# Two-part group norm, with the first slab of the output projection made inside the end of a recurrence

## The diff under test

Group norm is made for tokens 0 to 255 while chunks 4 to 7 run, and for the other 320 after chunk 7. The four attention tiles of the mix are split inside the recurrence as well (their tiles no longer share memory with the values that the last chunks read), and both halves of the first output slab (`first_slab(0, t)` and `first_slab(1, t)`) are placed by hand between these steps, instead of by `products`. POOL takes the bonus addition and the low part of the first token part, and the split of the second slab is moved up into the recurrence's own program. The square-root table load moves to the end of the first pair's group. Cut to its core (blank lines and renamed semaphores left out):

```diff
             def tensor(pe):
-                for g in range(n):
+                for g in range(1 if ahead else 0, n):
                     products(pe, st, 0, g, 16, 4 * (g % 2), 0, hhi, hlo, first["ready"] if first and g == 0 else None)
...
-            r = Region(R)
-            ysq, yg = ([r.take(x, [128, T]) for _ in range(4)] for x in ("y_sq", "y_gated"))
-            warm = r.take("warm", [128, 1])
+            ysq, yg = ([at(x, [128, T], F32, RZ + 4 * T * (row + c)) for c in range(4)] for x, row in (("y_sq", ROW_K), ("y_gated", ROW_B)))
+            warm = at("warm", [128, 1], F32, G2)
             r = Region(slots_at + 4 * SLAB)
             gs = [at("gate", [128, T], F32, RZ + 4 * T * 12)] + [r.take("gate", [128, T]) for _ in range(3)]
             assert r.at <= WHI0
-            r = Region(RZ)
-            mhi, mlo = r.take("mix_hi", [128, KT, T], F32R), r.take("mix_lo", [128, KT, T], F32R)
-            gnorm = at("group_norm", [NH, T], F32, R2)
+            mhi, mlo = at("mix_hi", [128, KT, T], F32R, RZ), at("mix_lo", [128, KT, T], F32R, RZ + 4 * T * ROW_A)
+            gnorm = at("group_norm", [NH, T], F32, RZ + 4 * T * 13)
+            PARTS = (slice(0, 256), slice(256, T))
+            WIDTH = (256, T - 256)
...
                 sp.wait_ge(bg_ready, 4)
-                sp.wait_ge(yg_ready, 4)
+                sp.wait_ge(yg_ready, 8)
...
+                def center(part):
+                    for c in G4:
+                        pe.matmul(ps[:, 4 + c, 0:WIDTH[part]], cmat[:, :], zz[:, ROW_V + c, PARTS[part]], start=True, stop=True).then_inc(yc_ps, 1)
+                def head_sums(part):
+                    for c in G4:
+                        pe.wait_ge(yc_sb, 4 * part + c + 1)
+                        last = pe.matmul(ps[0:NH, 3, 0:WIDTH[part]], hsum[:, c, :], ysq[c][:, PARTS[part]], start=(c == 0), stop=(c == 3))
+                    last.then_inc(gv_ps, 1)
+                def spread(part, c, bank):
+                    pe.matmul(ps[:, bank, 0:WIDTH[part]], hback[:, c, :], gnorm[:, PARTS[part]], start=True, stop=True).then_inc(gb_ps, 1)
+                def first_slab(j, t):
+                    g = st_out["base"]
+                    c0 = t * 256 + 128 * j
+                    for n, (w, x) in enumerate(((whi, mhi), (whi, mlo), (wlo, mhi))):
+                        for half in range(2):
+                            last = pe.matmul(ps[:, 2 * j + half, 0:HT], w[g % 2][:, c0:c0 + 128], x[:, t, half * HT:(half + 1) * HT],
+                                             start=(t == 0 and n == 0), stop=(t == KT - 1 and n == 2))
+                    return last
                 sample()
                 for us in PAIRS:
                     for u in us:
@@ -2657,46 +2689,62 @@
                         solve_rest(u)
                     for u in us:
                         transfer(u)
-                    for n in range(2 * us[0], 2 * us[0] + 4):
-                        chunk(n)
-
+                    if us[0] == 0:
+                        for n in range(4):
+                            chunk(n)
+                chunk(4)
+                pe.wait_ge(xm_sb, 4)
+                pe.wait_ge(n2_sb, 4)
+                pe.wait_ge(c_sb, 4)
+                pe.wait_ge(y_sb, 4)
+                center(0)
+                chunk(5)
+                head_sums(0)
+                pe.wait_ge(yc_sb, 4)
+                pe.wait_ge(yg_ready, 4)
+                chunk(6)
+                wait_banks(pe, st_out, 0, 0, 16)
+                pe.wait_ge(w_lo_ready, st_out["base"] + 1)
+                pe.wait_ge(y_sb, 6)
+                pe.wait_ge(s_sb, 7)
+                pe.wait_ge(mix_lo_nsa, 1)
+                first_slab(0, 0)
+                pe.wait_ge(gn_ready, 1)
+                spread(0, 0, 2)
+                spread(0, 1, 3)
+                chunk(7)
+                pe.wait_ge(mix_lo_nsa, 2)
+                first_slab(0, 1)
+                for c in (2, 3):
+                    pe.wait_ge(gb_taken, c - 1)
+                    spread(0, c, c)
                 pe.wait_ge(y_sb, 8)
                 pe.wait_ge(sy_sb, 1)
                 pe.wait_ge(s_sb, 9)
-                pe.wait_ge(c_sb, 4)
-                for c in G4:
-                    for half in range(2):
-                        last = pe.matmul(ps[:, 2 * c + half, 0:HT], cmat[:, :], zz[:, ROW_V + c, half * HT:(half + 1) * HT], start=True, stop=True)
-                    last.then_inc(yc_ps, 1)
-                pe.wait_ge(yg_ready, 1)
-                for c in G4:
-                    pe.wait_ge(yc_sb, c + 1)
-                    for half in range(2):
-                        last = pe.matmul(ps[0:NH, half, 0:HT], hsum[:, c, :], ysq[c][:, half * HT:(half + 1) * HT], start=(c == 0), stop=(c == 3))
-                last.then_inc(gv_ps, 1)
-                pe.wait_ge(yg_ready, 2)
+                center(1)
+                pe.wait_ge(mix_lo_nsa, 3)
+                first_slab(0, 2)
+                pe.wait_ge(gb_taken, 4)
                 for c in G4:
                     last = pair(pe, cols8(2, c), Sv[0][:, c, :], id2)
                 last.then_inc(pT_ps, 1)
-                pe.wait_ge(gv_m, 1)
+                head_sums(1)
+                pe.wait_ge(mix_lo_nsa, 4)
+                first_slab(0, 3)
                 pe.wait_ge(pT_sb, 1)
-                pe.wait_ge(yg_ready, 4)
-
-            def spread(pe, c):
-                pe.wait_ge(gn_ready, 1)
-                if c >= 2:
-                    pe.wait_ge(gb_taken, c - 1)
-                for half in range(2):
-                    last = pe.matmul(ps[:, 4 + 2 * (c % 2) + half, 0:HT], hback[:, c, :], gnorm[:, half * HT:(half + 1) * HT], start=True, stop=True)
-                last.then_inc(gb_ps, 1)
-
-            def mix_ready(pe, t):
-                for c in ((), (), (), (0, 1), (), (2,), (3,), ())[t]:
-                    spread(pe, c)
-                if t < 4:
-                    pe.wait_ge(mix_lo_nsa, t + 1)
-                else:
-                    pe.wait_ge(mix_lo_rw, t - 3)
+                pe.wait_ge(gv_m, 2)
+                for t in range(4):
+                    first_slab(1, t)
+                pe.wait_ge(gn_ready, 2)
+                for c in G4:
+                    pe.wait_ge(yg_ready, 5 + c)
+                    spread(1, c, 4 + c)
+                for t in range(4, KT):
+                    for part in range(2):
+                        pe.wait_ge(mix_lo_rw[part], t - 3)
+                    first_slab(0, t)
+                    last = first_slab(1, t)
+                last.then_inc(slab_done, 1)
...
-                    pool.wait_ge(mix_hi_ready, t + 1)
+                    pool.wait_ge(mix_hi_nsa, t + 1)
                     pool.tensor_tensor(mlo[:, t, :], mixf[:, t, :], mhi[:, t, :].bitcast(F32), ALU.subtract).then_inc(mix_lo_nsa, 1)
+                A = PARTS[0]
+                def low_first(c):
+                    pool.wait_ge(mix_hi_rw[0], c + 1)
+                    pool.tensor_tensor(mlo[:, 4 + c, A], mixf[:, 4 + c, A], mhi[:, 4 + c, A].bitcast(F32), ALU.subtract).then_inc(mix_lo_rw[0], 1)
+                for c in G4:
+                    pool.wait_ge(gb_taken, c + 1)
+                    pool.tensor_tensor(mixf[:, 4 + c, A], yg[c][:, A], BV[:, 4 + c, A], ALU.add).then_inc(mix_rw[0], 1)
+                    if c >= 2:
+                        low_first(c - 2)
+                low_first(2)
+                low_first(3)
                 pool.wait_ge(wkv_out, 160)
+                pool.wait_ge(gb_ps, 8)
+                split_lo(pool, st_out, 0, 1, 16)
...
+                    if us[0] == 0:
+                        act.activation(warm[:, :], ones[:, 0:1], ACT.Sqrt)
+                        for n in range(4):
+                            token_outputs(n)
+                def mix_high(t):
+                    act.copy(mhi[:, t, :], mixf[:, t, :]).then_inc(mix_hi_nsa, 1)
+                def squares(part, c):
+                    act.wait_ge(yc_ps, 4 * part + c + 1)
+                    act.activation(ysq[c][:, PARTS[part]], ps[:, 4 + c, 0:WIDTH[part]], ACT.Square).then_inc(yc_sb, 1)
+                def root(part):
+                    act.wait_ge(gv_m, part + 1)
+                    act.activation(gnorm[:, PARTS[part]], gnorm[:, PARTS[part]], ACT.Sqrt).then_inc(gv_std, 1)
+                def mix_high_rw(part, c):
+                    act.wait_ge(mix_rw[part], c + 1)
+                    act.copy(mhi[:, 4 + c, PARTS[part]], mixf[:, 4 + c, PARTS[part]]).then_inc(mix_hi_rw[part], 1)
+                act.wait_ge(xm_sb, 4)
+                mix_high(0)
+                token_outputs(4)
                 for c in G4:
-                    act.wait_ge(yc_ps, c + 1)
-                    act.activation(halves(ysq[c][:, :]), ps[:, 2 * c:2 * c + 2, 0:HT], ACT.Square).then_inc(yc_sb, 1)
-
-                def mix_high(t):
-                    act.copy(mhi[:, t, :], mixf[:, t, :]).then_inc(mix_hi_ready, 1)
+                    squares(0, c)
+                token_outputs(5)
```

(109 more changed lines are left out.)

## The computation

```python
s_t, y = lax.scan(step, s0.astype(f32), xs)          # state recurrence, all tokens
mu = jnp.mean(y, axis=-1, keepdims=True)             # group norm, per token and head
var = jnp.mean(jnp.square(y - mu), axis=-1, keepdims=True)
y = (y - mu) * lax.rsqrt(var + GN_EPS)
y = y * ln_w + ln_b
y = y + jnp.sum(r_h * k_mod * rk, axis=-1, keepdims=True) * v_h
y = y.reshape(b, t, RWKV_WIDTH) * g                  # gate
...
out = jnp.einsum('btd,df->btf', jnp.concatenate([nsa, y], axis=-1), w_out)
x = x + out                                          # then the norm and the feed-forward part
```

## The kernel as it stood

| what | before |
|---|---|
| median of 3 runs | 1835.37 us (1833.59 to 1835.53) |
| span of the profiled execution | 1831.3 us |
| PE matmul busy | 1746.8 us, 95% of the span |
| PE weight load busy | 1661.9 us, 91% |
| DVE busy | 818.8 us, 45% |
| POOL busy | 703.1 us, 38% |
| ACT busy | 530.4 us, 29% |
| chain that ended last | PE 70% of the span, DVE 1% |

### Profiler output for the unedited kernel

The page is one execution under the profiler, slowest core; times in us unless marked ns, Lnnn a source line. Parts: engine busy times, 40 slices in busy tenths (PEclk is TensorE's granted clock), DMA queues, the critical chain, the costliest instruction groups (busy, mean ns, idle before and its releaser), DMA issues.

```text
span 1831.3 us, 35942 instructions
## 1 busy us (share of the span) xinstructions
PE 1746.8 (95%) x15660; PEld 1661.9 (91%) x15660; DVE 818.8 (45%) x1653; ACT 530.4 (29%) x913; POOL 703.1 (38%) x283
## 2 busy tenths in 40 slices
PE   6989898999879998999999999999999999999998
PEld 6977786589667996999999999999999999999998
DVE  5251885324554443665420554542246455024531
ACT  5132664333322122322221222321223222112221
POOL 2200000023223102655644565655656565345642
PEclk9989999999899997999999999999999999999999
DMA  5540522332101001222132222322222222322122
GB/s 150 126 59 24 173 91 64 99 109 75 32 3 49 4 4 49 70 93 92 59 87 88 91 80 62 90 93 89 73 93 71 91 70 76 87 93 93 61 72 93
DMA packets 159420, 140.84 MB, mean 77 GB/s; under 512 B 16186, under 2 KB 154974, under 8 KB 158878
## 3 DMA queue, kind: packets, MB, share of 16 engines
q1 hardware_dynamic: 159262, 138.53, 25.6%
HBM read 132.62 MB, written 10.02 MB: 78 GB/s over the span
## 4 chain that ended last, share of the span: by engine, by line
PE 70%; DVE 1%; POOL 0%; ACT 0%; issue 0%
PE ps L310 60%; PE ps L2227 8%; PE ps L2690 0%; PE ps L2416 0%; POOL mix_lo L2732 0%; PE ps L2669 0%; PE ps L2675 0%; PE ps L494 0%; PE ps L2487 0%; PE ps L543 0%; DVE y_gated L2940 0%; DVE mixf L2942 0%; DVE mix_lo L2936 0%; PE ps L491 0%; PE ps L492 0%
## 5 line engine op out<-in xcount | busy, mean ns | idle before, releaser
L271 POOL TENSOR_TENSOR w_lo<-w_raw,w_hi 128x2048 fp32r<-128x2048 f32 (+3 forms) x108 | 455.3, 4216 | 746.6 <-ACT w_hi L265 746.6
L310 PE MATMUL ps<-h_hi,w_hi 128*128 128x288 f32 x1792 | 385.0, 296 | 0.0
L310 PE MATMUL ps<-h_lo,w_hi 128*128 128x288 f32 x1792 | 384.2, 295 | 0.0
L310 PE MATMUL ps<-h_hi,w_lo 128*128 128x288 f32 x1792 | 384.2, 295 | 0.0
L265 ACT ACTIVATE w_hi<-w_raw 128x2048 fp32r<-128x2048 f32 (+3 forms) x108 | 188.3, 1744 | 483.6 <-PE ps L310 443.3
L310 PEld LDWEIGHTS ps<-h_hi,w_hi 128*128 128x128 f32 x1792 | 287.2, 188 | 0.3
L310 PEld LDWEIGHTS ps<-h_lo,w_hi 128*128 128x128 f32 x1792 | 286.9, 188 | 0.0
L310 PEld LDWEIGHTS ps<-h_hi,w_lo 128*128 128x128 f32 x1792 | 286.9, 188 | 0.0
L310 PE MATMUL ps<-g_hi,w_hi 128*128 128x288 f32 x704 | 151.5, 296 | 0.0
L310 PE MATMUL ps<-g_hi,w_lo 128*128 128x288 f32 x704 | 151.0, 295 | 0.0
L310 PE MATMUL ps<-g_lo,w_hi 128*128 128x288 f32 x704 | 151.0, 295 | 0.0
(11 more groups left out here) (505 smaller groups left out, 2978.1 us busy)
## 6 DMA issues: line engine op xcount, KB each, us to landing
w_raw<-in_ffn_up SPq DMA_DIRECT2D x44, 1024.0 KB, 5.1
w_raw<-in_ffn_down SPq DMA_DIRECT2D x16, 768.0 KB, 4.8
w_raw<-in_w_in_odd SPq DMA_DIRECT2D x12, 1024.0 KB, 5.1
w_raw<-in_ffn_down SPq DMA_DIRECT2D x16, 640.0 KB, 4.4
w_raw<-in_w_in_even SPq DMA_DIRECT2D x7, 1024.0 KB, 5.4
w_raw<-in_w_in_even SPq DMA_DIRECT2D x6, 872.0 KB, 9.9
BT<-rv SPq DMA_DIRECT2D x8, 520.0 KB, 4.0
seg<-in_cache_cmp_kv SPq DMA_DIRECT2D x32, 128.0 KB
```

What stands on the lines that cost most here:

```text
L271: pool.tensor_tensor(slab_view(wlo[slot], st), slab_view(raw[slot], st), slab_view(whi[slot], st).bitcast(F32), ALU.subtract).then_inc(w_l ...
L310: last = pe.matmul(ps[:, bank + 2 * j + half, 0:HT], w[slot][:, c:c + 128], x[:, xs + t, half * HT:(half + 1) * HT], start=(t == 0 and n = ...
```

## On the chip

The edit saved 0.63% of the run time.

The changed kernel takes 1822.82 us (median of 4 runs, 1822.34 to 1826.44) against 1835.45 us (1833.59 to 1838.66) for the kernel before: 12.6 us less, ratio 0.9937 with a 95% interval of 0.9922 to 0.9953. The forecast was 1818.0, so the time lies inside the range and 4.8 us above the point. The profiled spans are 1831.3 and 1820.6 us.

A forecast was written before the change was run, and what follows sets the result against it. The prediction took a serial chain in which PE waits as the bound: 44.9 us less 25.5 of PE work gives at most 19.4, less 2 for waits 17.4, so 1835.4 - 17.4 = 1818.0 us, range 1814.5 to 1826.

The forecast's parts named there:

- the serial chain with its waits and half clock: From the end of chunk 7 to the first slab's end: PE waits and falls to 1.2 GHz; stretch 44.9 us.
- the change removes no PE work: In the stretch after chunk 7: the same PE work stays, 25.5 us at full clock.
- the second part's root and reciprocal: After chunk 7: reciprocal of 2.1 us lies under four tiles of the slab's second half, 3.2 us of products.
- the later slabs pass the gain on: After the first slab: later slabs are bound by PE, so the gain of 17.4 us reaches the end.
- DVE at the tail: Recurrence tiles: three DVE steps, 1.26 us per tile against 1.6 us of products; only about 1 us exposed.
- full clock once the gaps were gone: Stretch after chunk 7: PE expected to stay at full clock, 2.4 GHz, a product taking 0.133 us.
- a bound of 19.4: Most the change can give after chunk 7: 44.9 us of stretch less 25.5 us of PE work.
- the first tile's start: At the tail: PE's exposed wait for DVE at the first tile, about 1 us off the gain.
- small waits: Beside the chunks: small waits may cost another 1 us of the gain.
- 728.5: End of the first slab in the kernel before: 735.04 less 6.5 us for 49 products of the second slab.
- centring, head sums, spreading and state transpose: PE work after chunk 7 at full clock: 4.15 + 3.98 us, and an estimated 4.6 for spreading and state transpose.

## Review

### Why the prediction was right in sign and short in size

**The main cause of the gain is PE's clock, kept up by having products to run.** Between the last chunks and the end of the first output slab the kernel before took 54.90 us and the changed one 43.69. For the same 460 PE records the busy time fell from 46.33 to 38.17 us (8.2) and the idle time from 8.57 to 5.52 (3.1); the mean granted clock of that stretch rose from 0.75 to 0.92. In the kernel before PE was at 1.2 GHz for about 27 us, in the changed one for about 7. That a fuller PE keeps its clock higher is shown apart from the rest of the change: with 58 products whose result nothing reads put into PE's waits of the kernel before, and its group norm left as it was, the stretch lost 6.25 us (1830.15 us, ratio 0.9965): over half of the gain comes without shortening any dependence.

**What in the change brings it.** Not that the first part of the norm runs beside the recurrence: with it moved behind the last chunk the stretch took 43.72 us, the same. PE is busy throughout the chunks anyway, so interleaving only moves its work. Two things are left, and only the first was measured by itself. The attention rows of both output tiles are there to run while root, reciprocal and gating are made for a part: with POOL's split held back, putting those 48 products behind the spreading cost 6.2 us (38.98 to 45.15), 3.6 as waits and 2.6 as clock. But with these rows behind the spreading, where they ran while DVE made its steps for the recurrence tiles, the stretch was still 9.75 us shorter than before, and PE no longer waited ahead of those tiles, where it had waited 5.2 us in three waits for DVE's low parts. That share lies in the norm of the last 320 tokens alone, or in the order at the tail (four spreadings together, the attention rows behind or ahead of them, twelve products per tile where there were six); no run separates the two.

**Right:** that the serial chain with its waits and half clock bounds the stretch in the kernel before; that the change removes no PE work; that the second part's root and reciprocal vanish under the slab's second half (the chain has 26 products in a row on PE from 697.41 to 700.97); that the later slabs pass the gain on (from the first slab's addition to the last one of that line of the kernel it is 898.9 us, before and after).

**The step that failed: DVE at the tail.** The prediction priced three steps per tile at 0.42 us each, scaled from a low part of 0.75 us that had run with POOL quiet, and so exposed about 1 us ahead of the first recurrence tile. PE waited 5.3. The change had moved POOL's split of the second weight slab, 4.63 us, to just that place: it began at 704.09, DVE's low part at 704.29, and the latter ended at 709.07, 0.35 us after POOL's. With the split held back the low part took 0.50 us, PE's wait fell to 1.0, which is the exposure that the prediction had, and the kernel came to 1820.00 us (ratio 0.9909); with the split in four pieces the low parts were held 1.1 us a time. The Trainium skill, "SBUF — State Buffer", section "Who interferes with whom", says that a DVE instruction with two SBUF inputs contends with a GpSimd instruction (POOL here) that reads SBUF, that what they share is an exclusive lock, and that the order of issue decides which of them blocks. The trace agrees: POOL was first by 0.20 us, only DVE's operations with both inputs in SBUF were held, and with the split in four those with one input in PSUM took 0.47 us beside it. It could have been read from the trace of the kernel before, where the low parts of the next input, made from `xT`, (also two SBUF inputs) range from 0.81 to 4.62 us for one and the same shape. A pair that began at 744.82, while POOL ran a weight split from 744.20 to 748.80, took 6.50 us; a pair at 769.35, with no split running, took 1.55:

```profile
L429 DVE SCALAR_TENSOR_TENSOR h_lo<-xT,vec,h_hi x24: 814/2948/4618, 732.0 to 1399.2; 128x576 fp32r<-128x576 f32 x24
```

**The second miss: the clock did not stay up.** The prediction expected full clock once the gaps were gone. It fell at about 706.7, in the wait, and came back at about 713.5; the products from 709.22 on, 4.3 us, ran at half speed in it, some 2 us lost. Removing the 5.3 us wait did not prevent it: with a longest wait of 1.0 us the clock still fell, for 3.4 us. Why it falls stays open.

**The balance.** The forecast was 17.4 us less, to 1818.0: a bound of 19.4 less 1 for the first tile's start and 1 for small waits. The kernel got 12.6 us faster, and the stretch gave 11.2. Between the bound and the 11.2 stand the wait of 5.3, about 2 for the clock and 0.25 of small waits (PE's idle time of 5.5 less the 5.3): 7.6 of the 8.2, and the rest is not assigned. The small waits beside the chunks, put at 1 us, so were 0.25. Both misses made the kernel slower than forecast, and the range was wide enough for them. Two smaller slips cancel inside the bound, which is luck: the first slab ended near 729.3 and not 728.5, and centring, head sums, spreading and state transpose took 13.5 us at full clock in the changed kernel and not 12.7. With the wait behind POOL taken away the stretch was 15.9 us shorter than before, near the 17.4 forecast.

### What to carry to other kernels

When a chain of small steps stands between two dense stretches of matmuls, look for products that do not depend on it and put them into its waits, and look at how few products stand between two waits of the chain. Count the gain twice, once for the idle time and once for what the clock gives back in the work that follows. Where those products stand mattered here (6.2 us); that the small steps of the first part were interleaved with a stretch in which PE was already full did not (43.72 against 43.69 us). Before moving a long POOL operation that reads SBUF, look at which DVE operations with two SBUF inputs run in its new place: if one is on the critical path, hold the POOL operation back or cut it into pieces, and price the DVE step by its longest time in the profile, not its shortest.

### What the hardware showed beyond expectation

- The granted clock fell with PE hardly idle. In the kernel before with products put into its waits PE was busy for 4.42 of the five us from 690 and 5.00 of the next five, and the clock went to half at about 697.5. What lets it fall was not tested, so a busy PE in the profile is no promise of full clock. The Trainium skill, "TensorE: Matmul & The Clock Gate", section "What's actually happening", has the clock set by how busy PE has been recently; here it fell while the profile showed PE busy for 9.42 of ten us.
- The clock came back at different distances from the fall, 3.4 us (changed kernel with POOL's split held back) to 27 us (before). In between PE ran products, with waits in the kernel before and without one in the other.
- Cutting a POOL operation of 4.63 us into four made it 5.85 us beside DVE (1.40 to 1.52 us a piece). Whether DVE held POOL in turn, or a piece costs more than its share, was not separated.
